# The last 144 weight chunks of an encoder layer issued by GpSimd, on the queue of the gathers

### What does this kernel compute?

```python
z = x @ w_in[l]
a_gate_in, a_x, d_q, d_k, d_v, m_q, g = split_columns(z, IN_SPLITS)
...                                   # RG-LRU, differential attention, attention to 256 memory rows
merged = (gates[:, :, 0] * (br_a @ w_branch_lru[l])
          + gates[:, :, 1] * (br_d @ w_branch_diff[l])
          + gates[:, :, 2] * (br_m @ w_branch_mem[l]))
x = layer_norm(DEEPNORM_ALPHA * x + merged @ w_out[l], ln1_g[l], ln1_b[l])
...                                   # peer_ffn: q = xt @ w_q, two top-16, then
u = u_table[eb]
h = jnp.einsum("td,tkd->tk", xb, u)
w = gb * jax.nn.gelu(h, approximate=False)
y = jnp.einsum("tk,tkd->td", w, v_table[eb])
x = layer_norm(DEEPNORM_ALPHA * x + y, ln2_g[l], ln2_b[l])
```

### What does the change do?

GpSimd issues chunks 104 to 247 on its software queue, in a loop ahead of the gathers, with the same waits for a free buffer; the padding of `padq` moves into that loop, ahead of chunk 172, and the constants (`iota`) come behind it. SyncE issues chunks 0 to 103 with what stands between them, and then `skT`, `out`. The chunks of GpSimd count on the semaphores of the gathers (`rows_in`).

```diff
+SOFT = AX_AT[-1] + 12 + RAW
...
-        arrived = lambda m: (raw_in[m % RAW], 16 * (m // RAW + 1))
-        gathered = lambda m: (rows_in[m % RAW], 16 * ((m - NCH) // RAW + 1))
+        arrived = lambda m: (raw_in[m % RAW], 16 * (m // RAW + 1)) if m < SOFT else (rows_in[m % RAW], 16 * ((m - SOFT) // RAW + 1))
+        gathered = lambda m: (rows_in[m % RAW], 16 * ((m - SOFT) // RAW + 1))
...
+        def load(engine, landed, m):
+
+            fam, g, j = ORDER[m]
+            if m >= RAW:
+                engine.wait_ge(pe_done, m - RAW + 1)
+            w = chunk_width(m)
+            engine.dma_start(raw[m % RAW][:, 0:w], t_in["w_" + fam][g, j]).then_inc(landed[m % RAW], 16)
...
-            for m in range(NCH):
+            for m in range(SOFT):
...
-                if m == KEY_LOAD:
-
-                    sp_.wait_ge(pe_done, V_END + 1)
-                    sp_.dma_start(skT[:, :, :], t_in["skT"]).then_inc(sk_in, 16)
-                load(m)
+                load(sp_, raw_in, m)
+
+            sp_.wait_ge(pe_done, V_END + 1)
+            sp_.dma_start(skT[:, :, :], t_in["skT"]).then_inc(sk_in, 16)
...
-            pool.wait_ge(m_score, KT // 2)
-            pool.memset(padq[:, :], 0.0).then_inc(pad_zero, 1)
+            for m in range(SOFT, NCH):
+                if m == DS:
+                    pool.wait_ge(m_score, KT // 2)
+                    pool.memset(padq[:, :], 0.0).then_inc(pad_zero, 1)
+                load(pool, rows_in, m)
```

### What did one profiled run look like?

How to read it: one execution, slowest core, us unless ns; L and a number is a source line. 1 busy time by engine, 2 the same in 40 slices (tenths; PEclk the granted TensorE clock), 3 DMA queues, 4 the chain that set the end, 5 groups by cost and what they waited for, 6 DMA issues and landing times.

```text
span 975.9 us, 10008 instructions; the slowest of 8 cores (971.6 to 975.9 us)
## 1 busy us (share of the span) xinstructions
PE 741.7 (76%) x4096; PEld 408.6 (42%) x4096; DVE 328.9 (34%) x617; ACT 178.2 (18%) x335; POOL 114.0 (12%) x124
## 2 busy tenths in 40 slices
PE   2888988898899879999999896656665742037965
PEld 0554655465565455566666553211002220035500
DVE  3134433443354212211212331121004449998001
ACT  1134134413415101121000130100000313001100
POOL 1002111211112000000000000000000222345420
PEclk9999999998999978888889997575656875557656
DMA  9999999999999999999999999999999999999993
GB/s 282 348 340 342 331 342 343 334 344 343 341 334 343 342 332 340 344 337 336 343 341 333 341 341 335 342 345 336 342 341 339 325 333 343 337 339 340 341 333 115
DMA packets 47037, 324.13 MB, mean 332 GB/s; under 512 B 5898, under 2 KB 6058, under 8 KB 11434
## 3 DMA queue, kind: packets, MB, share of 16 engines
q1 hardware_dynamic: 37584, 261.64, 78.9%
q0 software_dynamic: 9216, 61.66, 18.5%
q10 hardware_dynamic: 192, 0.19, 0.1%
HBM read 328.66 MB, written 0.26 MB: 337 GB/s over the span
## 4 chain that ended last, share of the span: by engine, by line
DMA 55%; PE 29%; DVE 12%; issue 2%; POOL 1%; SPq 0%; ACT 0%; POOLq 0%; DVEq 0%; ACTq 0%
PE ps L1027 13%; PE ps L1061 8%; DMA raw<-in_w_ax 7%; DMA raw<-in_w_out 7%; DVE raw L1001 7%; DMA raw<-in_w_a 7%; DMA raw<-in_w_g 7%; DMA raw<-in_v,vidx 6%; DMA raw<-in_w_mq 6%; DMA raw<-in_w_mem 4%; DMA raw<-in_w_k 3%; DMA raw<-in_w_diff 3%; DMA raw<-in_w_wq 3%; DMA raw<-in_w_v 2%; PE ps L1072 2%
## 5 line engine op out<-in xcount | busy, mean ns | idle before, releaser
L1027 PE MATMUL ps<-xT,raw 128*128 128x256 f32 x1024 | 259.7, 418 | 28.8 <-DMA raw<-in_w_ax 19.0
L1027 PEld LDWEIGHTS ps<-xT,raw 128*128 128x128 f32 x1024 | 213.8, 211 | 83.1 <-DMA raw<-in_w_ax 32.0
L1061 PE MATMUL ps<-raw,xoT 128*32 128x512 f32 x736 | 105.2, 641 | 23.3 <-DMA raw<-in_w_mq 16.1
L444 ACT ACTIVATE quarters_<-ps 128x512 f32<-128x512 f32 (+3 forms) x71 | 39.6, 564 | 332.1 <-PE ps L1061 332.1
L1061 PE MATMUL ps<-raw,merged 128*32 128x512 f32 x256 | 50.5, 894 | 29.8 <-DMA raw<-in_w_out 16.7
L1001 DVE SCALAR_TENSOR_TENSOR raw<-raw,ps 128x2048 f32<-128x2048 f32 x32 | 71.1, 2279 | 0.1
L1289 PE MATMUL ps<-raw,smat 128*32 128x512 f32 x256 | 46.5, 846 | 19.8 <-DMA raw<-in_v,vidx 19.8
L731 DVE COPY kT<-ps 128x256 f32<-128x256 f32 x16 | 6.8, 425 | 154.0 <-PE ps L1027 154.0
L426 POOL DMA_INDIRECT raw<-in_u,idx x32 | 35.8, 1120 | 195.1 <-DVE idx L829 134.0
L1072 PEld LDWEIGHTS ps<-ident,quarters_ 128*128 128x128 f32 (+1 forms) x264 | 32.0, 158 | 62.7 <-issue 45.8
L1072 PE MATMUL ps<-ident,quarters_ 128*128 128x128 f32 (+1 forms) x264 | 47.9, 312 | 3.5 <-ACT quarters_ L444 2.9
(11 more groups left out here) (253 smaller groups left out, 711.6 us busy)
## 6 DMA issues: line engine op xcount, KB each, us to landing
raw<-in_w_g SPq DMA_DIRECT2D x48, 1024.0 KB, 31.7
raw<-in_w_ax SPq DMA_DIRECT2D x16, 1024.0 KB, 32.3
raw<-in_w_a SPq DMA_DIRECT2D x16, 1024.0 KB, 32.5
raw<-in_w_k SPq DMA_DIRECT2D x16, 1024.0 KB, 30.2
raw<-in_w_q SPq DMA_DIRECT2D x16, 1024.0 KB, 31.3
raw<-in_w_lru SPq DMA_DIRECT2D x16, 1024.0 KB, 28.6
raw<-in_w_v SPq DMA_DIRECT2D x16, 1024.0 KB, 25.1
raw<-in_w_diff SPq DMA_DIRECT2D x16, 1024.0 KB, 33.5
```

The costliest lines, as they stand in the source:

```text
L444: act.activation(quarters_[0:rows, n % 3, 0:cols], ps[bank][0:rows, 0:cols], ACT.Copy).then_inc(z_made, 1)
L1027: last = pe.matmul(psW[w % 2][:, 0:TOK], weights[:, k, :], xT[:, k, :], start=k == 0, stop=k == KT - 1)
L1061: last = pe.matmul(ps[GROUPS[e][3]][OWN * k:OWN * (k + 1), 0:c.stop - c.start], stationary(fam, of, j, k), weights[:, k, c], start=first, ...
```

### What were the times without the change?

| | |
|---|---|
| time before, median of 3 | 977.73 us (976.92 to 978.74) |
| profiled execution | 978.04 us, span 975.9 us |
| cores' spans | 971.6 to 975.9 us |
| busy share of TensorE, VectorE, ScalarE, GpSimd | 76%, 34%, 18%, 12% |
| read from memory | 328.66 MB, 337 GB/s over the span |
| SyncE's queue (q1) | 261.64 MB, 78.9% of the 16 DMA engines' span |
| GpSimd's queue (q0) | 61.66 MB, 18.5% |

### What happened to the run time?

Change in run time: +0.43%.

The kernel became slower: 979.97 us (median of 21 runs, 977.63 to 993.42) against 977.61 us for the kernel before beside it. The ratio is 1.0043, with a 95% interval of 1.0025 to 1.0061, so 2.4 to 6.0 us slower.

The account below looks back on a forecast made before the run. The prediction took the kernel as bound by transfers, at about 341 GB/s. It summed +4 us for stopped transfers and -1 us for the end of the mixing to +3 us, forecasting 980.5 us, with a range of 975.0 to 989.0 us.

Parts of the forecast that it names:

- The bound: Whole kernel: bound by transfers, DMA share 1.00 at about 341 GB/s, so a 1 MB chunk takes 3.1 us.
- Which transfers overtake: From chunk 104, near 317 us: GpSimd's queue gets a third to a half, so chunk 102 comes 13 to 22 us later.
- Where the transfers stop: At the mv chunks: a delay of about 18 us uses up the 14.1 us lead; transfers stand still some 4 us.
- What TensorE does behind the handover: From 350 us to past 500 us: TensorE is full and can't make up the delay of chunk 102.
- The issue cost: On GpSimd: issuing a transfer costs it about 1 us, well under the 3.1 us a chunk takes.
- What comes back: At the gathers: their mixing with wq chunks ends, worth 1 us at most, as the DMAs are busy there anyway.

### Why was the prediction right on the time, and where its steps were off?

The forecast was 980.5 us, slower by about 3 us; 979.97 us was measured, 2.4 us above the kernel before by the medians (ratio 1.0043, 1.0025 to 1.0061). The main cause of the outcome: at the handover, where GpSimd starts with chunk 104, its chunks overtake those that SyncE has issued before. TensorE, which needs them in order, starves until chunk 102, the last but one of SyncE's, then frees no buffer while it works on it, and 4.2 us of transfers are lost (292.9 GB/s where 341.2 had been moved, over 30 us, mean of the cores). With no handover at all, GpSimd issuing all 248 chunks, the kernel took 977.95 us against 978.02 (ratio 1.0001, 0.9988 to 1.0015), and the stretch ran at 341.6 GB/s.

**The bound.** The prediction said that the DMA engines, full at 341 GB/s, set the time, so that only a stop of theirs can cost anything. Right: where the chunks overtook each other (324 to 342 us) the engines still moved 339 GB/s, and nothing was lost; the loss began when they ran dry.

**Which transfers overtake.** Right, and the size too: chunk 102 was to come 13 to 22 us late, and came 21.1 us late on core 7 (367.78 us) and 19.6 us on the mean of the cores. (The 4 to 7 MB of the working, at 3.1 us each, are 12 to 22 us.) But the share rested on a wrong reading. The prediction took a third to a half for the newer queue, a third of it from four late `wq` chunks beside the first gathers. In the trace of the change SyncE's queue moved 2.96 MB in 467 packets and GpSimd's 3.13 MB in 462, in the same 18 us: half each. The Trainium skill, DMA: Bandwidth & Descriptors, section Queues, rings and completion order, says that each engine takes turns between the queues that have work for it, a packet at a time; the trace agrees, with the even numbers of packets. The old reading failed because the gathers met a queue that was nearly empty: from 776 to 788 us SyncE's queue moved only 0.25 MB in the kernel before, against 3.59 MB of the gathers. These last 37 packets came over 12 us and more, and TensorE did other work between the chunks, which is why the last `wq` chunks looked late.

**Where the transfers stop.** This step failed, though its number came out. The prediction let TensorE carry its delay for 100 us and more, until the `mv` chunks, where a transfer took 14.1 us to land (its lead), and took an 18 us delay less that lead, 4 us, for the stop. Measured, the stop was at once, near 375 us, and at `mv` the lead was 15.9 us, not used up. What counts is the ring of 13 buffers and not the lead further down: while TensorE waits for a chunk of the old queue, the new queue's chunks land in the other buffers. When TensorE has chunk 102, at 367.78 us, less than 3 MB are still to land (2.8 MB moved from 368 to 378.5 us), and TensorE then holds on to that one wide chunk for 9.36 us. GpSimd issued nothing from 354.74 to 377.44 us. That 4 us predicted and 4.2 us measured agree is chance.

**What TensorE does behind the handover.** The prediction had this only as "full and can't make it up". The runs point to it as what sets the size. With the handover in the `v` stage, where each landed chunk is used in 1.8 us, 0.9 us of transfers were lost and the ratio was 1.0012 (0.9995 to 1.0028). With the handover at the first `diff` chunk, where TensorE stood 4.26 us for the normed attention branch, 4.2 us were lost and the kernel took 980.75 us against 977.26. The overtaking was of like size in the two (the last old chunk came 27 and 31 us late), so it alone does not set the loss; but the two handovers stand in different stages, and nothing was run that changes TensorE's hold on the buffers and nothing else. Part of that hold is the clock: starved, core 7 had a granted clock of 0.50 (1.2 GHz) from 360 to 370 us, and the wide chunk took it 9.36 us, while the next one, at 1.00 (2.4 GHz), took 7.07 us. Nor did TensorE stay at its old pace: core 0 of the kernel before had a granted clock of 0.82 from 375 to 525 us, between the two levels, and core 7 of the change had 1.00. But core 7 had 0.98 there before too, so no gain is read from this.

**The issue cost.** A transfer by GpSimd was put at about 1 us and harmless; it took 0.53 us, and the kernel with 248 of them was as fast as the one before within the interval (0.9988 to 1.0015). So the software queue moved these weights as fast as SyncE's.

**What comes back.** The prediction gave 1 us for the end of the mixing of gathers and `wq` chunks. From 750 to 800 us the cores did move more, 341.0 GB/s for 332.6, 1.2 us, but that was not its cause: with all chunks on GpSimd's queue nothing is mixed there either, and the stretch had 332.2. What raised it was not settled. It did rise in the three other kernels that lost 4 us of transfers or more (337.8 to 340.0 GB/s; their changes: GpSimd waits for chunk 102, GpSimd takes the memory rows, the handover stands at chunk 200), and hardly in the one that lost 0.9 us (334.4), so it goes with the stop and may be a return of part of it.

Not all of a stop is seen in the time. On the mean of the eight cores' spans, which scatters less than the slowest core, the kernel in which GpSimd first waits for chunk 102 is 2.8 us longer than the kernel before run beside it (5.0 us lost), the one with the handover at chunk 200 is 2.7 us longer (4.2 lost), the one at chunk 184 is 0.4 us longer (0.9 lost), and the one without a handover within 0.1 us. The same holds for the change, with 4.2 us lost and 2.4 us in the medians. Besides the 1.2 us above, the rest is made up at the very end, where the engines run out one after another; nothing was run that takes this apart.

**The way out that was tried.** Letting GpSimd wait until chunk 102 had landed gave TensorE its chunk at 348.64 us, and cost 5.0 us of transfers instead: 980.62 us against 977.26. The engines finish their parts of a chunk at different times, and the wait ends with the last; behind it stood only one more chunk to keep the others busy. The Trainium skill, DMA: Bandwidth & Descriptors, section Why a DMA increments its semaphore by 16 and not by 1, says that only the full count means that all data has landed; the trace agrees, the engines fell idle from about 343 us and GpSimd issued at 348.90.

### What carries over to other kernels?

Where a ring of buffers is used strictly in order, a change of the issuing queue in the middle of the stream lets later chunks take half of the engines from those ahead of them, and the ring fills with chunks that nobody can use yet; on the profile it shows as DMAs full with the user idle, followed by the user busy or held up and the DMAs not full. The price is paid at once, and it depends on how long the user then holds the buffers: 4.2 us of transfers behind a wide chunk or a dependency, 0.9 us where chunks are used in 1.8 us. Keep one stream on one queue (no loss here with all 248 chunks on either), and don't mend a handover with a wait for a chunk that is near the end of the old queue.

### What did the runs show of the hardware that was not expected?

- Two queues with work share the engines evenly, 2.96 and 3.13 MB in 18 us, at no loss of the sum (339 GB/s), though one of them held the older work.
- The end of a queue is ragged: waiting for its last but one chunk left the engines at under a quarter of their rate for 5 us (74, 57, 25, 25, 49 GB/s in five slices of 1 us, where 341 are usual).
- Direct transfers of 1 MB by GpSimd took 0.53 us each on it, half of the 0.99 us of a gather.
